# Decoder block: the last two projection tiles finished inside the first units of attention, the last index score tile one tile later, and loads and small steps in another order

## The edit

The last two tiles of the last projection chunk (values of the DSA heads) get banks of their own: half of their products is done before attention, the other half after units 0 to 3, and VectorE empties them after units 3 and 5. ScalarE does one exponential of a single column ahead of the chunk's last evacuated tile. The last index score tile moves by one projection tile. The counting steps come at 7 in 6 tiles, not 4 in 3. Three row tiles, not four, are marked before attention, the fourth among the FoX heads' units. The forgetting terms of heads 2 to 7 are loaded inside their head's other loads; the loads of heads 0 and 1 are issued later among the last chunk's stores. The FoX outputs' squares and their root are at other units.

```diff
@@ -50,7 +50,7 @@
 MANTISSA = 23
 SIGN_TILES = (6, 7)
 BISECT = len(EXPONENTS) + MANTISSA
-SCORE_TILES = (0, 1, 2, 3, 5, 6)
+SCORE_TILES = (0, 1, 2, 3, 5, 7)
 COUNT_TILE = 8
 SOFT = DH ** -0.5
 
@@ -82,7 +82,7 @@
     between[divmod(at, TT)] = [("forget",)]
     while step < BISECT:
         here = between.setdefault(divmod(at, TT), [])
-        for _ in range(1 + (at % 3 == 0)):
+        for _ in range(1 + (at % 6 == 0)):
             if step < BISECT:
                 here.append(("count", step))
                 step += 1
@@ -106,7 +106,7 @@
 TWO_PI_B = float(np.float32(round((2 * np.pi - 6.28125) * 2 ** 20) / 2 ** 20))
 TWO_PI_C = float(2 * np.pi - 6.28125 - round((2 * np.pi - 6.28125) * 2 ** 20) / 2 ** 20)
 ROPE_STEPS = 19
-CHOICE_TILES = ((6, 7), (1, 3, 5, 6, 7), (1, 3, 5, 6, 7), (1, 4, 6, 7))
+CHOICE_TILES = ((1, 2, 4, 6, 7), (1, 2, 3, 5, 6, 7), (1, 2, 3, 4, 5, 6, 7), (1, 2, 3, 5, 6, 7))
 CHOICE_LATE = {TT * hd + t: 1 for hd, tiles in enumerate(CHOICE_TILES) for t in tiles}
 MOD_TILES = {hd: (6, 7) if hd < 6 else (1, 2, 6, 7) for hd in (*range(4, 12), 13)}
 MOD_AT = [(hd, t) for hd, tiles in MOD_TILES.items() for t in tiles]
@@ -123,6 +123,8 @@
 EVAC_AT = {PAIR * p + at: (p, half) for p in range(N_PAIR) for half, at in enumerate((17, 24))}
 BACK_AT = {PAIR * p + at: (p, half) for p in range(N_PAIR) for half, at in enumerate((20, 26))}
 NORM_AT = {PAIR * p + at: (p, half) for p in range(N_PAIR) for half, at in enumerate((20, 26))}
+SQUARE_AT = {TT * hd + t: i for i, (hd, t) in enumerate([(10, t) for t in (3, 4, 5)] + [(12, t) for t in range(5)])}
+ROOT_AT = 12 * TT + 6
 LAST_STEP = PAIR * (N_PAIR - 1) + 28
 Y_EARLY = 2
 
@@ -131,7 +133,10 @@
 WO_LAST = (0, 1)
 Y_GROUPS = [(k, half) for ks in (range(KT // 2, KT), range(KT // 2)) for half in range(2) for k in ks]
 CHOICE_OPS = 8
-CHOICE_EARLY = 4 * CHOICE_OPS
+CHOICE_EARLY = 3 * CHOICE_OPS
+HELD_TILES = (TT - 2, TT - 1)
+HELD_AT = {0: (TT - 2, 4), 1: (TT - 2, 6), 2: (TT - 1, 4), 3: (TT - 1, 6)}
+HELD_EVAC = {3: TT - 2, 5: TT - 1}
 
 MOD_UNITS = [9 * TT + 3, 9 * TT + 4, 12 * TT + 4, 12 * TT + 5, 13 * TT + 4, 13 * TT + 5, 14 * TT + 5, 14 * TT + 6]
 MOD_GROUP = (4, 5, 0, 1, 6, 7, 2, 3)
@@ -257,6 +262,11 @@
             plan[PAIR * p + at, place] = (p, PAIR_PRODUCTS[done:done + n])
         done += n
     return plan
+
+
+def proj_bank(ch, t):
+
+    return t if ch == NC - 1 and t in HELD_TILES else (TT * ch + t) % 4
 
 
 def y_bank(g):
@@ -492,6 +502,7 @@
         w_ready = sem("w_ready")
         pj_pe = sem("pj_pe")
         pj_ev = sem("pj_ev")
+        held_half = sem("held_half")
         ir_st = sem("ir_st")
         ix_hi = sem("ix_hi")
         ix_ready = sem("ix_ready")
@@ -667,6 +678,10 @@
                     src = v_dram[p // 4].rearrange("(t p) n -> p t n", p=P)[:, tiles, cols]
                     sp.dma_start(Vn[p % 2][:, tiles, :], src).then_inc(qkv_in[p % 2], 16)
 
+            def load_cum(hd):
+                sp.dma_start(CK[DH:DH + 2, hd % 2, :].bitcast(F32), cum_dram[:, hd, :]).then_inc(ckb_in[hd % 2], 16)
+                sp.dma_start(CQ[DH + 2:DH + 4, hd % 2, :].bitcast(F32), cum_dram[:, hd, :]).then_inc(ckb_in[hd % 2], 16)
+
             def load_qk(hd):
                 b, first, row = hd % 2, 0 if hd < NH else 2, hd % NH * DH
                 i = qk_home(hd)
@@ -677,6 +692,8 @@
                 sp.dma_start(KA[i][0:DH, :].bitcast(F32), k_high).then_inc(qk_in[b], 16)
                 sp.dma_start(QT[i][DH:P, :].bitcast(F32), q_low).then_inc(qk_in[b], 16)
                 sp.dma_start(KA[i][DH:P, :].bitcast(F32), k_high).then_inc(qk_in[b], 16)
+                if 2 <= hd < NH:
+                    load_cum(hd)
                 if hd < NH:
                     sp.dma_start(CQ[0:DH, b, :].bitcast(F32), q_high).then_inc(qk_in[b], 16)
                     sp.dma_start(CK[0:DH, b, :].bitcast(F32), k_low).then_inc(qk_in[b], 16)
@@ -688,23 +705,7 @@
                 rows = dram[2:4].rearrange("c (h d) s -> (c h) d s", d=DH)
                 return rows[:, i * HALF:(i + 1) * HALF, :]
 
-            def load_cum(hd):
-                if hd >= 2:
-                    sp.wait_ge(qk_pe, TT * (hd - 1))
-                sp.dma_start(CK[DH:DH + 2, hd % 2, :].bitcast(F32), cum_dram[:, hd, :]).then_inc(ckb_in[hd % 2], 16)
-                sp.dma_start(CQ[DH + 2:DH + 4, hd % 2, :].bitcast(F32), cum_dram[:, hd, :]).then_inc(ckb_in[hd % 2], 16)
-
-
             for ch in range(1, NC):
-                if ch == 6:
-                    sp.wait_ge(strip_ok, 4)
-                    sp.wait_ge(cum_out, 16)
-                    load_cum(0)
-                    load_cum(1)
-                    for i in range(2):
-                        sp.wait_ge(stage_out[i], stores_through(3))
-                    sp.wait_ge(sc_pe, IH * (TT - FIRST_TOPK))
-                    load_qk(0)
                 for t in range(TT):
                     q = TT * (ch - 1) + t
                     sp.wait_ge(pj_ev, TT * ch + t + 1)
@@ -720,7 +721,16 @@
                                      ).then_inc(stage_out[q % 2], 16)
                     if t < PIECES and ch + 1 < NC:
                         load_piece(PIECES * (ch + 1) + t)
-                    if ch == 6 and t == 2:
+                    if ch == 6 and t == 1:
+                        sp.wait_ge(strip_ok, 4)
+                        sp.wait_ge(cum_out, 16)
+                        load_cum(0)
+                        load_cum(1)
+                        for i in range(2):
+                            sp.wait_ge(stage_out[i], stores_through(3))
+                        sp.wait_ge(sc_pe, IH * (TT - FIRST_TOPK))
+                        load_qk(0)
+                    if ch == 6 and t == 5:
                         for i in range(2):
                             sp.wait_ge(stage_out[i], stores_through(5))
                         load_qk(1)
@@ -767,8 +777,6 @@
                     for i in range(2):
                         sp.dma_start(RX[i][:], rope_rows(qk_dram, i)).then_inc(rx_in, 16)
                         sp.dma_start(RT[i][:], rope_rows(qk_low_dram, i)).then_inc(rx_in, 16)
-                if 1 <= hd and hd + 1 < NH:
-                    load_cum(hd + 1)
                 if hd + 2 == NH:
                     sp.wait_ge(rope_d, 12)
                     for i in range(2):
@@ -1208,6 +1216,10 @@
                 if step[0] == "front":
                     front()
                 elif step[0] == "tile":
+                    if step[1] == NC - 1 and step[2] in HELD_TILES:
+                        continue
+                    if step[1:] == (NC - 1, HELD_TILES[0] - 1):
+                        act.activation(junk[:, 0:1], ones[:, 0:1], ACT.Exp)
                     if step[3:] != (0,):
                         evac_tile(step[1], step[2])
                 elif step[0] == "count":
@@ -1290,7 +1302,7 @@
                     evac_group(("C", ANGLE_UNITS.index(s)))
                 if s in MOD_UNITS:
                     evac_group(("M", MOD_GROUP[MOD_UNITS.index(s)]))
-                if s == 13 * TT + 2:
+                if s == ROOT_AT:
                     roots(1)
                 if s in EVAC_AT:
                     evac_output(*EVAC_AT[s])
@@ -1865,14 +1877,22 @@
                 dve.tensor_scalar(v, v, rstd[:, 1, r:r + 1], None, ALU.mult).then_inc(yn_ok, 1)
 
             LATE = 2 * DH
-            dve.wait_ge(pj_pe, NC * TT)
+            def evac_held(t):
+                n = (NC - 2) * TT + t
+                dve.wait_ge(pj_pe, (NC - 1) * TT + t + 1)
+                dve.wait_ge(stage_out[n % 2], stores_ahead(n))
+                dve.tensor_copy(stage[:, n % 2, :], PS[:, proj_bank(NC - 1, t), :]).then_inc(pj_ev, 1)
+
+            dve.wait_ge(held_half, len(HELD_TILES))
             for s in range(UNITS):
                 hd, t = divmod(s, TT)
                 biased(s)
+                if s in HELD_EVAC:
+                    evac_held(HELD_EVAC[s])
                 if s in NORM_AT:
                     normalise(*NORM_AT[s])
-                if hd == 12:
-                    square(t, GW, GW, (2, 1))
+                if s in SQUARE_AT:
+                    square(SQUARE_AT[s], GW, GW, (2, 1))
                 if hd == 14:
                     scaled(t, 1)
                 if hd == 15:
@@ -2208,7 +2228,11 @@
                     rows_of = range(KT // 2 if part == 1 else 0, KT // 2 if part == 0 else KT)
                 if q == 0 and rows_of.start == 0:
                     pe.wait_ge(mod1_ok, 2)
-                if q >= 4 and rows_of.start == 0:
+                held = ch == NC - 1 and t in HELD_TILES
+                dst = PS[:, proj_bank(ch, t), 0:w]
+                if held and rows_of.start == 0:
+                    pe.wait_ge(sign_cnt, len(SIGN_TILES) * BISECT)
+                elif q >= 4 and rows_of.start == 0:
                     pe.wait_ge(pj_ev, q - 3)
                 for k in rows_of:
                     n = PIECES * ch + k // 2
@@ -2221,15 +2245,17 @@
                         f, half = divmod(t, 2)
```

(18 more changed lines are left out.)

## What the kernel has to compute

```python
def hybrid_mixer(h, positions, w_in, b_forget, dsa_norm_g, fox_norm_g, w_out, k_top):
    proj = h @ w_in
    q_d, k_d, v_d, iq, ik, iw, q_f, k_f, v_f, f_logit = jnp.split(proj, SPLIT_POINTS, axis=-1)
    ...
    o_d = dsa_attention(q_d, k_d, v_d, iq, ik, iw, k_top).reshape(b, s, -1)   # top-k of the index score, then softmax
    log_f = jax.nn.log_sigmoid((f_logit + b_forget).astype(jnp.float32))
    o_f = fox_attention(...)          # softmax(q k + cum[q] - cum[k]) v
    y = jnp.concatenate([rms_norm(o_d, dsa_norm_g), rms_norm(o_f, fox_norm_g)], axis=-1)
    return y @ w_out

def reference(x, c, ...):
    mod = c_act @ ada_w[l] + ada_b[l]
    h = modulate(rms_norm(x, norm_attn_g[l]), sh1, sc1)
    x = x + g1[:, None, :] * hybrid_mixer(h, ...)
    h = modulate(rms_norm(x, norm_ffn_g[l]), sh2, sc2)
    x = x + g2[:, None, :] * swiglu(h, w_gate[l], w_up[l], w_down[l])
    return rms_norm(x, final_norm_g)
```

## The kernel as it stood

| | before |
|---|---|
| time, median of 3 runs | 1385.59 us (1383.53 to 1386.27) |
| the profiled execution | 1386.16 us, span 1384.4 us, mean granted clock 0.982 |
| TensorE busy | 1312.3 us, 95% of the span |
| VectorE busy | 978.1 us, 71% |
| ScalarE busy | 710.6 us, 51% |
| GpSimd busy | 771.7 us, 56% |
| DMA | 219.42 MB, mean 158 GB/s |
| chain that ended last | TensorE 68%, VectorE 13%, issue 6%, DMA 4%, ScalarE 4% |

### Its profile

How to read it: one execution, slowest core, us unless ns; L and a number is a source line. 1 busy time by engine, 2 the same in 40 slices (tenths; PEclk the granted TensorE clock), 3 DMA queues, 4 the chain that set the end, 5 groups by cost and what they waited for, 6 DMA issues and landing times.

```text
span 1384.4 us, 19542 instructions
## 1 busy us (share of the span) xinstructions
PE 1312.3 (95%) x6595; PEld 1072.3 (77%) x6595; DVE 978.1 (71%) x1583; ACT 710.6 (51%) x1428; POOL 771.7 (56%) x518
## 2 busy tenths in 40 slices
PE   1999999999998999999999899999999999999996
PEld 0988778887776777678888788888888888788885
DVE  4563769999766877666569666555556666489998
ACT  6623446665387778774345344333444333454545
POOL 0151426536005200421027899888899984798985
PEclk9799999999999999999999999999999999999998
DMA  9131324433658998725010333233333234998874
GB/s 382 54 99 54 122 83 146 138 121 125 183 115 203 303 297 237 225 88 194 38 44 31 100 120 110 90 114 99 115 115 112 86 122 151 385 360 300 288 233 161
DMA packets 138124, 219.42 MB, mean 158 GB/s; under 512 B 11725, under 2 KB 66181, under 8 KB 137002
## 3 DMA queue, kind: packets, MB, share of 16 engines
q1 hardware_dynamic: 138026, 218.18, 48.4%
HBM read 166.43 MB, written 51.71 MB: 158 GB/s over the span
## 4 chain that ended last, share of the span: by engine, by line
PE 68%; DVE 13%; issue 6%; DMA 4%; ACT 4%; POOL 2%; SPq 2%; ACTq 0%; DVEq 0%; POOLq 0%
PE PS L2173 17%; PE PS L2175 17%; PE PS L2174 17%; DVE marks_c L1662 5%; PE PS L2377 5%; PE PS L2333 4%; PE PS L2350 2%; DMA ada<-in_ada_w_dram 2%; POOL WSf L1031 1%; PE PS L2355 1%; DMA v_scratch<-stage 1%; DVE AS L2039 1%; PE PS L2352 1%; DMA rawa<-gu_scratch 1%; ACT LP L1273 1%
## 5 line engine op out<-in xcount | busy, mean ns | idle before, releaser
L1352 ACT CAST WS<-WSf 128x512 fp32r<-128x512 f32 x110 | 68.5, 623 | 205.5 <-POOL WSf L1031 204.6
L1043 POOL TENSOR_TENSOR WS<-WSf,WS 128x512 fp32r<-128x512 f32 x109 | 163.0, 1504 | 4.4 <-ACT WS L1352 4.4
L1031 POOL TENSOR_TENSOR WSf<-rawg 128x512 f32<-128x512 f32 x55 | 80.3, 1459 | 117.0 <-PE PS L2175 112.2
L2173 PE MATMUL PS<-yh,WS 128*128 128x512 f32 (+2 forms) x360 | 140.5, 390 | 1.5 <-DVE yl L1953 1.5
L2174 PE MATMUL PS<-yl,WS 128*128 128x512 f32 (+2 forms) x360 | 140.0, 389 | 0.0
L2175 PE MATMUL PS<-yh,WS 128*128 128x512 f32 (+2 forms) x360 | 140.0, 389 | 0.0
L2173 PE MATMUL PS<-BS,AS 128*128 128x512 f32 x308 | 121.0, 393 | 4.5 <-DVE BS L2044 2.1
L2175 PE MATMUL PS<-BS,AS 128*128 128x512 f32 x308 | 120.6, 392 | 0.0
L2174 PE MATMUL PS<-BS,AS 128*128 128x512 f32 x308 | 120.5, 391 | 0.0
L2039 DVE TENSOR_TENSOR AS<-rawa,AS 128x512 fp32r<-128x512 f32 x77 | 103.6, 1364 | 23.2 <-ACT AS L1411 23.0
L923 POOL TENSOR_TENSOR stagel<-stage,stageh 128x512 fp32r<-128x512 f32 x32 | 41.2, 1290 | 127.9 <-ACT stageh L1153 124.5
(11 more groups left out here) (336 smaller groups left out, 3789.1 us busy)
## 6 DMA issues: line engine op xcount, KB each, us to landing
rawb<-in_w_down_dram SPq DMA_DIRECT2D x132, 256.0 KB, 4.8
rawa<-gu_scratch SPq DMA_DIRECT2D x77, 256.0 KB, 4.8
gu_scratch<-GS SPq DMA_DIRECT2D x55, 256.0 KB, 4.6
raw<-in_w_in_dram SPq DMA_DIRECT2D x24, 512.0 KB, 4.1
rawg<-in_w_gate_dram SPq DMA_DIRECT2D x22, 512.0 KB, 4.3
rawu<-in_w_up_dram SPq DMA_DIRECT2D x22, 512.0 KB, 4.2
ada<-in_ada_w_dram SPq DMA_DIRECT2D x8, 1024.0 KB, 15.7
qk_scratch<-stageh SPq DMA_DIRECT2D x32, 256.0 KB, 2.0
```

The lines of the kernel that those rows point to most:

```text
L1031: pool.tensor_tensor(WSf[m % N_SLOT][:], left(i, mat, a), left(i, mat, b), ALU.add if sign > 0 else ALU.subtract).then_inc(ws_sum, 1)
L1043: pool.tensor_tensor(lo, WSf[m % N_SLOT][:] if b else left(i, mat, a), hi.bitcast(F32), ALU.subtract).then_inc(ws_ready, 1)
L2173: pe.matmul(dst, left[0], right[0], start=first, stop=False)
```

## Timing with the edit

The edit saved 0.6% of the run time.

The changed kernel takes 1377.43 us (median; 1375.33 to 1380.03) against 1384.99 us for the kernel before, timed beside it: ratio 0.994, 95% interval 0.9921 to 0.9959, so 7.6 us faster (5.7 to 10.9). The profiled execution took 1376.92 us.

The account below looks back on a forecast made before the run. TensorE was taken to bound the kernel where the change acts, so only its idle stretches could be won: 2.2 + 3.4 + 1.4 + 2.0 - 0.8 = 8.2 us, giving 1377.4 us, within 1372.0 to 1383.0.

Parts of the forecast that it names:

- Index score tile: TensorE's 2.3 us wait for the score tile's banks, still read by VectorE, goes with the tile one projection tile later: 2.2 us.
- The fifth head's wait: A head's first logits product waits 3.6 us; forgetting terms issued before rope loads remove it: 3.4 us plus 1.4 of clock.
- Entry: Start of attention, TensorE idle 1.3 us twice; held products and an earlier table switch fill it: 2.0 us gained.
- the first gap: TensorE's 1.3 us idle in 370 to 375 us, at the entry of attention; should close.
- the second, which was to close in part: TensorE's 1.3 us idle in 380 to 385 us, at the entry of attention; should close in part.
- Two parts priced at nothing: Counting steps before attention, and the FoX outputs' squares and root in later heads: no gain counted for either.
- Selection operations and late values: Eight more selection operations in VectorE's share of attention and values loaded later: 0.8 us taken off the gain.
- The way to the slower side: Values and third head's loads come late: two stalls with dips (2 x 5.4 us), no entry gain, 1389.4 us; slower 0.07.

## Looking back

### Why the total was right and several of its terms were not

The forecast was 1377.4 us, the time is 1377.43 us. That they meet is luck: the gain of 7.6 us is known to 5.7 to 10.9 us, and the errors of the sum cancel. The main cause of the gain, by TensorE's lead in the traces (how much earlier the changed kernel starts the same matmul), is three idle stretches that the change shortens: the root of the FoX outputs with its squares (2.5 us; with them put back the kernel took 1382.77 us), the entry of attention (1.9 us; without the held tiles 1381.75 us) and the counting of the top keys (2.8 us in the two traces, of which 1.7 are the change's; with it put back 1381.83 us). Together these are 6.1 us, and the index score tile takes 0.8 us back. What is left of the 7.6 us is not placed; the fifth head, below, may keep a part of its gain. Of the three only the root is clear of noise by its time alone. The forecast had only the entry.

- **Index score tile, 2.2 us off: wrong sign.** The step that failed is that a tile between would remove the wait. VectorE's work after the last score tile also feeds the cumulative sums, which were left where they were, so the wait of 2.3 us became one of 4.5 us there. The kernel came into the fourth projection chunk 0.8 us later than before, counted from the start of the index scores; with the tile put back alone it won 1.15 us in this stage and took 1376.96 us.
- **The fifth head's wait, 4.8 us off: gained, then mostly lost again in the trace.** Loading the forgetting terms ahead of the rope loads did remove 3.6 us of wait and the dip of the clock from 1.00 to 0.91 in that window: the lead grew by 5.1 us, from 2.64 to 7.76. But TensorE then arrived before the first modulation weights: VectorE waited 2.34 us and needed 3.41 us for a row, and 4.3 us of lead went within one head. The step that failed is reading a removed wait as time at the end without asking what the faster engine meets next. Moved alone in the kernel before, this load brought 2.8 us (0.6 to 5.0). With the two rows put off, the loss came four units later and the time stayed at 1377.95 us. How much of the 4.8 us is kept on average is open: the traces show 0.7 to 5.6 us given back, the medians about 2.8 us kept.
- **Entry, 2.0 us off: right in size.** TensorE's lead grew by 1.9 us from the last chunk to the fifth unit, and the kernel without held tiles lost 1.6 to 2.3 us there and 2.4 us in its median (its interval overlaps the changed kernel's). The split was not as forecast: the first gap gave all of it, and of the second, which was to close in part, both waits (0.63 and 0.67 us) are still there.
- **Two parts priced at nothing are most of the gain in the traces.** The step that failed is that the sum counted three idle stretches and left these two out without a reason. Counting steps at seven in six tiles match what VectorE can feed (4.66 us a step, 5.44 us a tile: 7 x 4.66 = 32.6 = 6 x 5.44), where four in three want 18.6 us of the 16.3 there are; ScalarE's evacuations no longer fall behind. The lead grew by 2.8 us there; undoing it alone cost 1.7 us in the trace. The rest is not the counting's: it includes a wait of 0.71 us for GpSimd's weight split that the kernel before has, and that two other kernels with four steps in three tiles have not. The FoX root, moved from a third unit of a head to a seventh, puts ScalarE's two table loads of 1.28 us behind longer units: waits of 0.62 and 1.23 us became one of 1.01, and the granted clock behind them, 0.70 of 5 us before, stays at 1.00. The lead grew by 2.5 us, and the kernel with this part undone lost 2.9 us in its trace.
- **Selection operations and late values, 0.8 us against: the first came, the second did not.** A moved marking operation of 2.28 us stands ahead of a bias in the fourth head, TensorE waits 1.35 us there, and the lead falls by 1.0 us; all seven kernels with the moved operations have this wait, 1.33 to 1.36 us each, and neither the kernel before nor the one with the load moved alone, which mark at the old places, has it. The way to the slower side, late values, did not happen: TensorE has no wait for the values' loads.

The Trainium skill, "ScalarE: Activation LUTs", section "What ACT_TABLE_LOAD costs", gives about 1283 ns for a load; the trace agrees with 1.28 us. It adds about 1380 ns of drain; no row here shows one: in the kernel before the load at 570.52 starts 0.02 us after the row ahead of it ends.

```profile
570.30 0.20 ACT L1273 ACTIVATION_READ_ACCUMULATOR LP<-LP,nmin 128x1 f32 x1
570.52 1.28 ACT L1278 ACT_TABLE_LOAD   x1
```

The sum in the traces, as growth of the lead: -0.8 (scores) + 2.8 (counting) + 1.9 (entry) - 1.0 (selection) + 5.1 - 4.3 (fifth and sixth head) + 2.5 (root) + 1.2 (start of the gate and up products) = 7.4 us, which with small drifts makes 7.5 us near the last down products. About 1 us of the counting and the 1.2 us belong to these two executions and not to the change, as far as the traces show. At the gate and up products there is no edit near: from 740 to 780 the granted clock is 0.87 in the kernel before and 1.00 in the changed one, it is 0.84 to 0.96 in all the other kernels' profiles, and they lose 1.2 to 3.0 us there against the changed kernel's. So the agreement of 7.5 with the 7.6 us of the medians is chance as well.

### What to carry to other kernels

When a wait is moved or removed, follow the same instruction in two traces until the lead stops changing: a lead that grows and shrinks again names the next limit. When one producer of a chain is moved later, move its consumers' places in the program too, or the wait only changes its name. Match a step that alternates between engines to the slower engine's rate, and put table switches behind the longest units.

### What the runs showed of the hardware that was not expected

A VectorE row of 1024 columns with two inputs in on-chip memory takes 1.27 us where GpSimd is idle. In the changed kernel such rows take 2.23 to 3.41 us beside GpSimd's rope work; in the other kernels some take less (1.80 us in the kernel before). In the changed kernel, VectorE and then GpSimd:

```profile
453.37 2.98 DVE L1847 SCALAR_TENSOR_TENSOR g1b<-adar,cact,g1b 128x1024 f32<-128x1024 f32 x1
...
457.42 1.27 DVE L1847 SCALAR_TENSOR_TENSOR g1b<-adar,cact,g1b 128x1024 f32<-128x1024 f32 x1
...
450.54 4.72 POOL L987 TENSOR_TENSOR RL<-RX,RH 128x1024 fp32r<-128x1024 f32 x2
```

The row of 2.98 us starts inside GpSimd's two operations, which end at 455.26; the row at 457.42 starts after them. It also goes the other way, in the kernel before, VectorE and then GpSimd:

```profile
446.31 1.28 DVE L1835 SCALAR_TENSOR_TENSOR g1b<-adar,cact,g1b 128x1024 f32<-128x1024 f32 x1
...
446.57 3.25 POOL L972 TENSOR_TENSOR RX<-RX,RT 128x1024 f32<-128x1024 f32 x1
449.77 2.40 POOL L973 TENSOR_TENSOR RX<-RX,RT 128x1024 f32<-128x1024 f32 x1
```

Here the row starts 0.26 us first and takes 1.28 us, and GpSimd's operation takes 3.25 us where the next one of the same shape takes 2.40. The Trainium skill, "SBUF — State Buffer", section "Who interferes with whom", says that a VectorE instruction with two such inputs contends with a GpSimd instruction that reads the same memory, and that the later one is blocked; the rows agree with it, and were not tested by an experiment of their own.
